# Seven block products for the down projection of a hybrid decoder trunk, with the differences of its input formed under the up products

## What was changed

The down projection goes by 2 x 2 blocks. One block group ("quad") stands for two down units: two tiles of 128 output features, a quarter of the hidden features in two sets of four tiles, and two halves of the tokens. It takes seven block products of 12 matmuls instead of eight. The hidden features are done in four quarters: eight plain up units and then four quads. Weight blocks come into a second buffer of two quads, their sums are formed on VectorE, rounded on ScalarE, and their low parts come from GpSimd and, for two blocks of the seven, from an accumulating load. The sums and differences of the hidden features are formed for each pair of up units in `corners`, `turns`, `hidden_low`, `turns_high` and `turns_low`. Scratch of the second layer norm moves, its squares are added on GpSimd, and weight units at the start of the next layer load after it.

TensorE:

```diff
-                for f in range(2):
-                    if f == 0:
-                        pair = [unit(L, U_FFN + k) for k in range(2)]
...
-                    with pe.Fori(0, 4 if f else 3) as i:
-                        for k in range(4):
-                            j = k if f else 4 + k
-                            gemm(L, T_FFN + 24 * f + j - k, 2 * i, k, [unit(L, U_FFN + 32 * f + j, i)], x_parts)
...
-                for m in range(KT):
-                    u = U_FFN + 48 + 2 * m
-                    gemm(L, T_FFN + 40, 0, m, [unit(L, u), unit(L, u + 1)], h_parts, norm_steps(2 * L + 1, m, 4, 6),
-                         ready=(hid_ready, 32 * L + 16 + 2) if m == 0 else None)
+                for q in range(4):
+                    for k in range(8 * q, 8 * q + 8):
+                        if k == 8 * q and q > 0:
+                            pe.wait_ge(q_dve, took(L, 4 * q - 1, BANK_LAST["Y"]))
+                        if k > 1:
                             gemm(L, T_FFN, 0, k, [unit(L, U_FFN + k)], x_parts)
+                    first_quad(L, 4 * q)
+                    for n in range(4 * q + 1, 4 * q + 4):
+                        quad(L, n, 2 * L + 1 if n == QUADS - 2 else None)

+            def product(n, p, out, kks=range(4), start=True):
+                for kk in kks:
+                    w_h, w_l = block_of(n, p, kk)
+                    hi, lo = h_operand(p, kk)
+                    nc.tensor.matmul(out, w_h, hi, start=start and kk == 0, stop=False,
+                                     skip_group_check=not start)
+                    nc.tensor.matmul(out, w_h, lo, start=False, stop=False, skip_group_check=not start)
+                    mm = nc.tensor.matmul(out, w_l, hi, start=False, stop=kk == 3, skip_group_check=not start)
+                return mm

+            def late_products(L, n, step=None):
+                need_block(L, n, 7)
+                pe.wait_ge(q_dve, took(L, n, 1))
+                product(n, 7, bank["X"], start=False).then_inc(q_done, 1)
+                if not first_of(n):
+                    need_block(L, n, 4)
+                    bank_taken(L, n - 1, "W")
+                    product(n, 4, bank["W"]).then_inc(q_done, 1)
...
+                need_block(L, n, 2)
+                pe.wait_ge(q_dve, took(L, n, 3))
+                product(n, 2, bank["Z"], start=False).then_inc(q_done, 1)
...
+                need_block(L, n, 3)
+                pe.wait_ge(q_dve, took(L, n, 4))
+                product(n, 3, bank["Y"], start=False).then_inc(q_done, 1)

+            def quad(L, n, step=None):
+                for p, name in ((1, "Z"), (6, "X"), (5, "Y")):
+                    need_block(L, n, p)
+                    bank_taken(L, n - 1, name)
+                    product(n, p, bank[name]).then_inc(q_done, 1)
+                late_products(L, n, step)

+            def first_quad(L, n):
+                early = ((1, "Z"), (6, "X"), (4, "W"), (5, "Y"))
+                pe.wait_ge(hid_split, 32 * L + 2 * (n + 2) + 2)
+                for p, name in early:
+                    need_block(L, n, p)
+                    bank_taken(L, n - 1, name)
+                    product(n, p, bank[name], range(3))
+                for i, (p, name) in enumerate(early):
+                    pe.wait_ge(hid_split, 32 * L + 2 * (n + 3) + (1 if i == 0 else 2))
+                    product(n, p, bank[name], (3,)).then_inc(q_done, 1)
+                late_products(L, n)
```

ScalarE:

```diff
+            def quad_high(L, n):
...
+                act.wait_ge(q_loaded[n % 2], 32 * use_of(L, n) + 32)
+                act.wait_ge(q_loaded12[n % 2], 16 * use_of(L, n) + 16)
+                nc.scalar.activation(q_hi[n % 2][:, 0, :], q_raw[n % 2][:, 0, :], ACT.Copy).then_inc(q_high, 1)
+                act.wait_ge(q_summed, 2 * g + 1)
+                nc.scalar.activation(q_hi[n % 2][:, 1:4, :], q_raw[n % 2][:, 1:4, :], ACT.Copy).then_inc(q_high, 1)
+                act.wait_ge(q_summed, 2 * g + 2)
+                nc.scalar.activation(q_hi[n % 2][:, 4:7, :], q_raw[n % 2][:, 4:7, :], ACT.Copy).then_inc(q_high, 1)
+                act.drain()
+                nc.scalar.activation(q_lo[n % 2][:, 2:4, :], q_hi[n % 2][:, 2:4, :].bitcast(F32), ACT.Copy, scale=-1.0)\
+                  .then_inc(q_high, 1)

+            def corners(L, i):
+                outs = ((h_raw[:, 0, :], b12), (h_raw[:, 2, :], h_raw[:, 1, :]))
+                for k in range(2):
+                    u = U_FFN + 2 * i + k
+                    if u + AHEAD < UNITS:
+                        high(L, u + AHEAD)
+                    unit_done(unit(L, u))
+                    if k == 0 and i > 0:
+                        act.wait_ge(hid_split, 32 * L + 2 * i - 1)
+                    nc.scalar.activation(outs[k][0], acc[k][:, 0:HT], ACT.Relu)
+                    nc.scalar.activation(outs[k][1], acc[k][:, 512:512 + HT], ACT.Relu).then_inc(acc_free[k], 1)
+                act.drain()
+                nc.scalar.activation(b12, b12, ACT.Square)
+                nc.scalar.activation(h_raw, h_raw, ACT.Square)
+                act.drain()
+                nc.scalar.activation(h_hi[i % 4], h_raw, ACT.Copy).then_inc(hid_hi, 1)

+            def turns_high(L, i):
+                act.wait_ge(hid_turned, 16 * L + i + 1)
+                nc.scalar.activation(t_hi[i % 4], t_raw[i % 4], ACT.Copy).then_inc(hid_thi, 1)

+                for q in range(4):
+                    for i in range(4 * q, 4 * q + 4):
+                        corners(L, i)
+                        turns_high(L, i)
+                        if i % 4 < 2:
+                            quad_high(L, i)
+                    quad_high(L, 4 * q + 2)
...
+                    quad_high(L, 4 * q + 3)
```

VectorE:

```diff
+            def sums_one(L, n):
+                raw_ = q_raw[n % 2]
+                dve.wait_ge(q_loaded[n % 2], 32 * use_of(L, n) + 32)
+                nc.vector.tensor_tensor(raw_[:, 5, :], raw_[:, 0, :], raw_[:, 1, :], ALU.add)
+                nc.vector.tensor_tensor(raw_[:, 1, :], raw_[:, 1, :], raw_[:, 3, :], ALU.add)
+                dve.drain().then_inc(q_summed, 1)
+                nc.vector.tensor_tensor(raw_[:, 4, :], raw_[:, 0, :], raw_[:, 1, :], ALU.add)

+            def turns(L, j):
+                t = t_raw[j % 4]
+                dve.wait_ge(hid_hi, 16 * L + j + 1)
+                dve.drain()
+                nc.vector.tensor_tensor(t[:, 0:2, :], h_raw[:, 0:2, :],
+                                        b12.unsqueeze(1).to_broadcast([P, 2, HT]), ALU.subtract)
+                dve.drain()
+                nc.vector.scalar_tensor_tensor(t[:, 2, :], t[:, 0, :], -1.0, h_raw[:, 1, :], ALU.mult, ALU.subtract)
+                dve.drain()
+                nc.vector.scalar_tensor_tensor(t[:, 3, :], t[:, 2, :], -1.0, h_raw[:, 2, :], ALU.mult, ALU.subtract)\
+                  .then_inc(hid_turned, 1)

+            def pair_slot(L, i):
+                turns(L, i)
+                hidden_low(L, i)
+                turns_low(L, i)
+                if i % 4 < 2:
+                    sums_one(L, i)
+                    sums_two(L, i)

+                for q in range(4):
+                    for i in range(4 * q, 4 * q + 4):
+                        pair_slot(L, i)
+                    first_slot(L, 4 * q)
+                    for n in range(4 * q + 1, 4 * q + 4):
+                        down_slot(L, n)
```

GpSimd:

```diff
+            def quad_low(L, n):
...
+                pool.wait_ge(q_summed, 2 * g + 2)
+                pool.wait_ge(q_high, 4 * g + 1)
+                tensor(0, 1)
...
+                pool.wait_ge(q_high, 4 * g + 4)
+                at = L * STORED + UNITS + 2 * n
+                pool.dma_start(q_lo[n % 2][:, 2:4, :], A["wst"][bass.ds(at, 2)].rearrange(
+                    "u p n -> p u n")[:, :, 512:1024].bitcast(F32R), accum_op=ALU.add).then_inc(q_added[n % 2], 16)
+                tensor(5, 7)
```

More of the change, by code:

```diff
@@ L283, in build, with scratch @@
         hdec = reg.take(256)
-        reg.restart(after_stores)
-        hhi = reg.take(FT, T, split=True)
         reg.restart(after_merged)
         part = reg.take(KT, T)
[L288 to L294, removed]
+        def scratch(of):
+            return Scratch(of(2 * T, 0).rearrange("p (a b) -> p a b", a=2), of(T, 1), of(T, 0), of(T, 1),
+                           *(of(QT, 1) for _ in range(4)))
@@ new lines, in build, with in_ring, both @@
+        reg.restart()
+        spot = [0, 0]
+        def in_ring(n, side):
+            spot[side] += n
+            return (whi_raw if side == 0 else whole)[:, 2:4, :].rearrange("p s n -> p (s n)")[:, spot[side] - n:spot[side]]
+        norm = [scratch(lambda n, side: reg.take(n)), scratch(in_ring)]
+        assert reg.at <= after_stores
+        def both(region, at, n):
+            return tuple(v[:, at:at + n * HT].rearrange("p (a b) -> p a b", a=n) for v in (region.t, region.split))
+        h_hi, h_lo, t_raw, t_hi, t_lo = [], [], [], [], []
@@ new lines, in build @@
+        at_a, at_b = 7168 + 14 * HT, after_merged + 30 * HT
```

(203 more changed lines are left out.)

166 lines of the change are left out of this document (115 added, 51 removed).

## The computation

```python
x = layer_norm(DEEPNORM_ALPHA * x + mix, ln1_g, ln1_b)
hid = jnp.square(jax.nn.relu(jnp.einsum('bld,df->blf', x, w_up)))          # 1024 -> 4096
x = layer_norm(DEEPNORM_ALPHA * x + jnp.einsum('blf,fd->bld', hid, w_down), ln2_g, ln2_b)  # 4096 -> 1024
```

## Baseline

| what | before |
|---|---|
| median of three runs | 2664.35 us (2663.1 to 2665.82) |
| span of the profiled execution | 2669.9 us |
| TensorE (PE) busy | 2552.2 us, 96%, 21408 matmuls |
| weight loads of TensorE (PEld) busy | 2421.9 us |
| VectorE (DVE) busy | 1167.0 us, 44% |
| ScalarE (ACT) busy | 1211.1 us, 45% |
| GpSimd (POOL) busy | 736.5 us, 28% |
| DMA | 353.43 MB, mean 132 GB/s |
| chain that ended last | PE 77%, DVE 8%, ACT 5%, DMA 4%, issue 4% |

### Profiler output for the unedited kernel

One profiled execution on the slowest core, in us unless ns is written; L12 is line 12 of the kernel. 1 busy time (PEld: TensorE's weight loads), 2 busy tenths in 40 slices (PEclk: granted clock), 3 DMA queues, 4 the chain that ended last, 5 costly groups with the idle time before them and its releaser, 6 DMA issues.

```text
span 2669.9 us, 51802 instructions
## 1 busy us (share of the span) xinstructions
PE 2552.2 (96%) x21408; PEld 2421.9 (91%) x21408; DVE 1167.0 (44%) x1907; ACT 1211.1 (45%) x1746; POOL 736.5 (28%) x563
## 2 busy tenths in 40 slices
PE   7989999999999999999999799999999998999997
PEld 6967899998999999999989579899999998999997
DVE  3443677776411631021253536777774126310213
ACT  3252676776533252132242526767765324422322
POOL 4312111111111354333353031111111124433331
PEclk9989999999999999999999899999999999999999
DMA  4234577766777223222222255676777762322221
GB/s 142 80 123 172 143 190 186 194 173 182 177 173 160 82 72 87 88 88 89 82 89 80 107 215 131 180 197 177 190 192 173 161 148 64 95 87 87 87 88 66
DMA packets 87521, 353.43 MB, mean 132 GB/s; under 512 B 10800, under 2 KB 10864, under 8 KB 80928
## 3 DMA queue, kind: packets, MB, share of 16 engines
q0 software_dynamic: 36064, 167.93, 25.7%
q1 hardware_dynamic: 51264, 182.74, 21.9%
HBM read 321.55 MB, written 29.07 MB: 131 GB/s over the span
## 4 chain that ended last, share of the span: by engine, by line
PE 77%; DVE 8%; ACT 5%; DMA 4%; issue 4%; DVEq 1%; ACTq 1%; POOL 1%; SPq 0%; POOLq 0%
PE acc L443 21%; PE acc L444 21%; PE acc L446 21%; DVE region L1503 2%; DMA out_stout<-region 2%; PE px L775 1%; DVE region L1615 1%; DVE region L1621 1%; PE acc L873 1%; PE acc L490 1%; DMA wring_parts<-in_wst 1%; PE px L787 1%; PE px L715 1%; PE px L637 1%; PE px L675 1%
## 5 line engine op out<-in xcount | busy, mean ns | idle before, releaser
L443 PE MATMUL acc<-xhi,whi 128*128 128x272 f32 x3552 | 988.8, 296 | 13.0 <-DMA wring_parts<-in_wst 9.4
L444 PE MATMUL acc<-xlo,whi 128*128 128x272 f32 x3552 | 959.9, 289 | 0.0
L446 PE MATMUL acc<-xhi,wring_parts 128*128 128x272 f32 x3552 | 737.4, 289 | 0.0
L924 ACT ACTIVATE whi<-wring 128x1024 fp32r<-128x1024 f32 x340 | 358.9, 1056 | 782.2 <-DMA wring<-in_wst 741.4
L443 PEld LDWEIGHTS acc<-xhi,whi 128*128 128x128 f32 x3552 | 670.3, 189 | 36.8 <-issue 32.4
L1762 POOL TENSOR_TENSOR wring_parts<-wring,whi 128x1024 fp32r<-128x1024 f32 x198 | 478.8, 2420 | 717.0 <-ACT whi L924 703.8
L444 PEld LDWEIGHTS acc<-xlo,whi 128*128 128x128 f32 x3552 | 670.1, 189 | 2.6
L446 PEld LDWEIGHTS acc<-xhi,wring_parts 128*128 128x128 f32 x3552 | 556.8, 188 | 0.0
L443 PE MATMUL acc<-region_parts,whi 128*128 128x272 f32 x1792 | 483.2, 289 | 0.0
L444 PE MATMUL acc<-big_parts,whi 128*128 128x272 f32 x1536 | 413.0, 288 | 0.0
L446 PE MATMUL acc<-region_parts,wring_parts 128*128 128x272 f32 x1792 | 370.7, 288 | 0.0
(11 more groups left out here) (236 smaller groups left out, 2782.5 us busy)
## 6 DMA issues: line engine op xcount, KB each, us to landing
wring<-in_wst SPq DMA_DIRECT2D x340, 512.0 KB, 3.6
wring_parts<-in_wst POOLq DMA_DIRECT2D x142, 512.0 KB, 6.6
region<-scratch_ac POOLq DMA_DIRECT2D x16, 1088.0 KB, 8.5
region<-in_st POOLq DMA_DIRECT2D x16, 1024.0 KB, 6.9
out_stout<-region POOLq DMA_DIRECT2D x16, 1024.0 KB, 7.6
big<-in_kc POOLq DMA_DIRECT2D x16, 768.0 KB, 6.5
big<-in_vc POOLq DMA_DIRECT2D x16, 768.0 KB, 8.1
out_kv<-region POOLq DMA_DIRECT2D x2, 3264.0 KB, 9.8
```

Source lines behind the costliest of these rows:

```text
L443: nc.tensor.matmul(o, w_hi_, hi, start=first, stop=False)
L444: nc.tensor.matmul(o, w_hi_, lo, start=False, stop=False)
L446: mm = nc.tensor.matmul(out[:, 512 * h:512 * h + HT], w_lo_, parts(h)[0], start=False, stop=last)
L924: hi = nc.scalar.activation(whi[:, slot, :], whole[:, slot, :], ACT.Copy)
```

## Forecast, written ahead of the run

The feed-forward stage was taken as bound by TensorE, if other engines keep it fed: 2664 - 48 + 64 + 22 + 8 = 2710 us, taken as 2700 for partly overlapping stalls, range 2655 to 2722.

## Measured

Slower: a run takes 2.6% more time than it did.

The changed kernel takes 2736.82 us (median of 6 runs, 2720.61 to 2741.99) against 2664.22 us for the kernel before; the ratio is 1.0258 with a 95% interval of 1.0235 to 1.0282. The forecast was 2700 us with a range of 2655 to 2722: the side was right, the time lies above the range.

A forecast was written before the change was run, and what follows sets the result against it.

The forecast's parts named there:

- 48 us of matmuls removed: Down projection: a pair of units takes 84 matmuls instead of 96, so 384 fewer, 48 us off the path.
- 64 us of waiting for accumulators under the up products: Up products: ScalarE and VectorE take about 15.5 us against 12, stalling TensorE 8 us in each of 8 quarters.
- 22 us at the first down block of each quarter: Each quarter's first down block waits for the last pair's hidden-feature differences, about 2.7 us, 22 us in all.
- 8 us for freed accumulators and late accumulating loads: Freeing the accumulators and accumulating loads that come late were put at some 8 us in the sum.
- The stalls partly overlap: TensorE's stalls were taken to overlap in part, so the sum of 2710 us was lowered to 2700.
- The step that failed: Under the up products, each quarter's two stalls were charged about 3.5 and 4.5 us, with nothing for matmuls after them.
- The rival: Set up for the follow-up runs: block products or other engines' heavier load slow the matmuls by themselves; no chance given.

## Review

### Why the prediction had the side right and the size too small

The main cause is this: under the up products ScalarE has to round a whole quad's weight blocks between emptying one pair of accumulators and the next, its chain of 14.2 us exceeds the 12 us of two units, TensorE waits, and after many of these waits its matmuls run at 1.2 GHz. TensorE waited 49.3 us for these accumulators, 0.9 in the kernel before. With ScalarE's rounding spread over two pairs of up units, VectorE's weight sums formed before the differences of the hidden features, and GpSimd's low parts later, the same work took 2671.79 us; with the sums moved ahead alone it took 2736.61 us, as long as the changed kernel.

- **48 us of matmuls removed: right.** 384 matmuls went, at 0.125 us each. That they would shorten the time only if the other engines keep up was the point of the forecast, and they did not.
- **64 us of waiting for accumulators under the up products: right in mechanism, a quarter too large.** ScalarE's chain measured 14.2 us where 15.5 was added up, and the waits came to 49.3 us (49.0 and 0.3 by accumulator; 0.9 before). The two waits of ScalarE for VectorE, 1.88 and 2.07 us, were in the sum. Not in it were the first quarters of the two layers, where ScalarE waited 4.94 and 3.94 us for weight loads before the relu; without these some 9 us the term would be 40 us.
- **22 us at the first down block of each quarter: right in kind.** It was 16.5 us in 16 waits. (By the forecast's own figures, 7.6 us less 4.5 in hand, a quarter's wait was 3.1 us and not the 2.7 it went on with.) Taking the wait away (with other hidden features in its place) gained only 10.1 us, because 14.9 us of waits for accumulators and accumulating loads took its place.
- **8 us for freed accumulators and late accumulating loads: slightly low.** In the changed kernel they were 11.5 us.
- **"The stalls partly overlap", which took 10 us off the sum: wrong, and helpful by luck.** All the waits are TensorE's own and follow one another. The three terms together, 94 us, were too large (77.3 us measured), so that the 84 us left of them came near the +75.5 us of idle time.
- **The step that failed: a stall was charged with its length alone.** The sum had no term for the matmuls behind a stall. They took 37.2 us more of TensorE's time than at the rate of before, as much as the fall of the mean granted clock from 0.985 to 0.972 accounts for (36.6 us). Without that part the measured waits and matmuls give -48.0 + 75.5 = +27.5 us, 2692 us on the median of before, inside the range; with it +64.7 us of span (72.6 us by the medians, as the profiled execution of the kernel before was longer than its median). Waits put into the kernel before, by extra copies on ScalarE and with nothing of the change, showed it alone: 16 waits added 42.3 us of waiting and 16.0 us of slower matmuls, and the time rose from 2661.65 to 2724.55 us.

The rival, that the block products or the heavier load of the other engines slow TensorE, fell: with the rounding spread, the up units ran 97 matmuls in 12 us at full clock beside all of that load, against 77 and 85 in two such stretches of the changed kernel, and the block products ran 98 in 12 us. What stays open: how the 64.8 us between the run with the sums moved ahead and the one with the rounding spread as well divide between ScalarE's shorter chain and VectorE, which GpSimd holds up less when it starts later. In the changed kernel itself that hold-up is small: its weight sums took at most 0.77 us each. And with the waits for the relu and for the last hidden features nearly gone (the latter by leaving some hidden features out of the first block of each quarter) the kernel took 2661.66 us, the time of before. Of the 48 us, 23.1 are then spent in the quads, the block groups of the down projection, on accumulators that VectorE has not yet taken (15.9 us) and on accumulating loads (7.2 us), and 8.2 on matmuls that are still slower (2512.4 us busy against 2552.2 - 48.0); where the rest goes was not followed.

### What to carry to other kernels

Fewer matmuls pay only if the engine that empties the accumulators fits its new work between two of them: add up its chain from the last matmul to the freed accumulator, with its waits for other engines, and compare it with the matmul time of the buffers in between. If it does not fit, spread the work over several such intervals before anything else; here that, with the sums formed earlier and GpSimd's part later, was worth 65 us. Charge a stall of a TensorE at full clock with more than its length: here a microsecond of waiting cost about 0.4 to 0.5 us more in slow matmuls (16.0 on 42.3, 37.2 on 75.5).

### What the hardware showed unexpectedly

- Waits of little more than 2 us were enough to bring the granted clock to 0.50 for some microseconds (1066 to 1072 us in the changed kernel); others of the same length were not, in the kernel before with waits put in (two waits of 2.1 us, one followed by 37 matmuls in 6 us, the other by 50) and in the changed kernel, whose next wait, of 2.16 us, reads by stretch:

```profile
1080.00:1086.00 6.00, 3.84 (x31) 3.77 (x31) 0.00 (x0) 5.57 (x10) 6.00 (x5) 1.00 0.69 142
1086.00:1092.00 6.00, 6.00 (x50) 6.00 (x49) 4.54 (x5) 2.80 (x5) 5.88 (x3) 1.00 0.49 122
```

  The clock stays at 1.00 and 50 matmuls follow in 6 us. So the price of a short wait varies, and an average over many of them is what can be forecast. The Trainium skill ("TensorE: Matmul & The Clock Gate", HAM oscillation — how this bites in real kernels) describes a kernel that pays this after every wait for a transfer; here the waits were for ScalarE, and the clock fell after some of them only.
- A VectorE sum of two SBUF inputs took 0.69 us alone and up to 8.2 us beside GpSimd's operations, in the run with the sums formed first. Under one series of GpSimd operations of the changed kernel (1068.86 to 1074.03) an operation with one of its inputs in PSUM, the memory of the accumulators, took the 1.00 us that it takes alone, and the next, with both in SBUF, 2.29 us instead of 1.29. That GpSimd is the cause is read from such coincidences in time; no run tested it alone. VectorE held up by GpSimd can so become the longest link of a chain on a third engine, though both show low busy shares.
